# POOL's subtractions cut into pieces, one phase's weights loaded ahead of its tables, one spread a unit later

### Which function is being tuned?

```python
# first stack, each layer
proj = rms_norm(x, g) @ w_in            # 1024 -> 3584
x = x + concatenate([ret, da]) @ w_out
h = rms_norm(x, ffn_norm_g)
x = x + (silu(h @ w_gate) * (h @ w_up)) @ w_down      # 1024 -> 2816 -> 1024
# second stack, each layer
h = modulate(rmsnorm(x, g_attn), sh1, sc1)            # and the same for ctx
q, k, v = attn_inputs(h, w_in, gq, gk, n_kv)          # q, k: per-head rms norm
q, k = apply_rope(q, cos, sin), apply_rope(k, cos, sin)   # layer 1
x = x + gt1 * (sliding_window_attention(q, k, v, k_c, v_c, sink) @ w_out)
x = x + gt2 * conv_ffn(modulate(rmsnorm(x, g_ffn), sh2, sc2), w_up, conv_w, conv_b, w_down)
```

### Which lines change?

Four edits. POOL's w_lo subtraction is issued as 4 instructions of a quarter of the columns each (256 of 1024, or 352 of 1408), and the h_lo subtractions of norm and fin2 as pieces of 256 columns; the semaphore is raised by the last piece. In q's phase of banded attention the sync queue issues the first two pairs of weights (pair 0 has nothing else ahead of it in that phase) before it waits for the norm and loads the three tables, and the other two pairs after them. The spread matmuls of k's inverse roots move from tile 5 of q's first unit to tile 2 of its second unit. The first pair of ACT's glu loop is unrolled.

```diff
+PIECES = 4
@@ sync
                 if roped(ph):
+                    weights(dict(ph, pairs=(0, 2)))
                     sp.wait_ge(n_xn_ready, KT * ph["norm0"])
                     sp.dma_start(s_cos[:], d["rope"][0]).then_inc(tab["rope"], 16)
                     sp.dma_start(s_sin[:], d["rope"][1]).then_inc(tab["rope"], 16)
                     sp.dma_start(s_band[:], d["band"]).then_inc(tab["swa"], 16)
                 if "weight" in ph:
-                    weights(ph)
+                    weights(dict(ph, pairs=(2, 4)) if roped(ph) else ph)
@@ gpsimd, split
                         pool.wait_ge(w_hi_ready, i * 2 + (u0 + par + 1))
-                        pool.tensor_tensor(w_lo[par][:, 0:cols], w_raw[par][:, 0:cols],
-                                           w_hi[par][:, 0:cols].bitcast(F32), ALU.subtract).then_inc(w_lo_ready, 1)
+                        for frm in range(0, cols, cols // PIECES):
+                            piece = slice(frm, frm + cols // PIECES)
+                            last = pool.tensor_tensor(w_lo[par][:, piece], w_raw[par][:, piece],
+                                                      w_hi[par][:, piece].bitcast(F32), ALU.subtract)
+                        last.then_inc(w_lo_ready, 1)
@@ gpsimd, lo_tiles
-                    pool.tensor_tensor(h_lo[:, k, 0:T], source(k), h_hi[:, k, 0:T].bitcast(F32), ALU.subtract
-                                       ).then_inc(h_pool, 1)
+                    for frm in range(0, T, 2 * P):
+                        last = pool.tensor_tensor(h_lo[:, k, frm:frm + 2 * P], source(k)[:, frm:frm + 2 * P],
+                                                  h_hi[:, k, frm:frm + 2 * P].bitcast(F32), ALU.subtract)
+                    last.then_inc(h_pool, 1)
@@ tensor, normed_units
                     unit(ph, 0, 0, first, ends[0])
-                    unit(ph, 0, 1, first)
+                    unit(ph, 0, 1, first, ends[0])
@@
-                    if k == 5:
+                    if k == (KT + 2 if ph["T"] == T2 and n == 2 else 5):
                         head_casts(ph, n // 2 - 1)
@@ scalar, glu
-                units_of(ph, body)
+                units_of(ph, body, peel=1)
```

### Where does the old version spend its time?

The page is one execution under the profiler, slowest core; times in us unless marked ns, Lnnn a source line. Parts: engine busy times, 40 slices in busy tenths (PEclk is TensorE's granted clock), DMA queues, the critical chain, the costliest instruction groups (busy, mean ns, idle before and its releaser), DMA issues.

```text
span 3067.4 us, 46468 instructions
## 1 busy us (share of the span) xinstructions
PE 2981.4 (97%) x16904; PEld 2398.4 (78%) x16904; DVE 1585.0 (52%) x2527; ACT 1144.6 (37%) x1735; POOL 1053.2 (34%) x458
## 2 busy tenths in 40 slices
PE   8999999999999999999999999999999899999999
PEld 6866788887857788877886687888888777878887
DVE  5357654556357544554315746541553348566372
ACT  4264441223274442232226733321332227543232
POOL 3433444443433444442220023332223240244443
PEclk9999999999999999999999999999999899999999
DMA  4421343433411344431111111121111110122222
GB/s 165 142 102 38 127 151 124 147 132 104 164 60 56 125 146 131 146 124 49 48 65 42 53 42 55 62 69 56 67 64 66 56 62 8 38 86 95 91 97 101
DMA packets 78029, 272.75 MB, mean 89 GB/s; under 512 B 8160, under 2 KB 15328, under 8 KB 77792
## 3 DMA queue, kind: packets, MB, share of 16 engines
q1 hardware_dynamic: 76256, 267.09, 26.2%
q10 hardware_dynamic: 1664, 4.18, 0.4%
HBM read 269.14 MB, written 2.10 MB: 88 GB/s over the span
## 4 chain that ended last, share of the span: by engine, by line
PE 58%; issue 26%; POOL 8%; DVE 5%; ACT 2%; POOLq 0%; DMA 0%; ACTq 0%; DVEq 0%
PE ps L663 43%; POOL w_lo L556 7%; PE ps L701 4%; PE ps L1085 1%; PE ps L772 1%; PE ps L1067 1%; PE ps L814 1%; DVE s_s L2081 1%; PE ps L928 1%; PE ps L917 1%; DVE s_s L2071 1%; PE ps L952 1%; PE ps L909 1%; DVE h_lo L1701 1%; PE ps L827 1%
## 5 line engine op out<-in xcount | busy, mean ns | idle before, releaser
L556 POOL TENSOR_TENSOR w_lo<-w_raw,w_hi 128x1024 fp32r<-128x1024 f32 (+1 forms) x364 | 945.0, 2596 | 1533.6 <-ACT w_hi L1178 1533.6
L663 PE MATMUL ps<-h_hi,w_hi 128*128 128x512 f32 (+1 forms) x2816 | 953.2, 372 | 8.2 <-POOL w_lo L556 4.2
L663 PE MATMUL ps<-h_hi,w_lo 128*128 128x512 f32 (+1 forms) x2816 | 945.1, 369 | 0.0
L663 PE MATMUL ps<-h_lo,w_hi 128*128 128x512 f32 (+1 forms) x2816 | 944.1, 368 | 0.0
L1178 ACT ACTIVATE w_hi<-w_raw 128x1024 fp32r<-128x1024 f32 (+1 forms) x364 | 406.4, 1116 | 1352.0 <-PE ps L663 1229.4
L663 PEld LDWEIGHTS ps<-h_hi,w_hi 128*128 128x128 f32 x2816 | 489.4, 188 | 116.2 <-issue 12.9
L663 PEld LDWEIGHTS ps<-h_hi,w_lo 128*128 128x128 f32 x2816 | 489.1, 188 | 90.8
L663 PEld LDWEIGHTS ps<-h_lo,w_hi 128*128 128x128 f32 x2816 | 488.4, 188 | 89.4 <-issue 0.7
L1855 DVE TENSOR_SCALAR conv_y<-u_pad,small 128x770 f32<-128x770 f32 (+1 forms) x88 | 176.3, 2004 | 192.2 <-ACT u_pad L1371 192.0
L1808 DVE SCALAR_TENSOR_TENSOR xT<-ps,mod,xT 128x512 f32 (+1 forms) x72 | 45.4, 659 | 306.7 <-PE ps L663 259.9
L1634 DVE CUSTOM_DVE_ANT_0 mod_junk<-mod_w,silu_c 128x1024 f32<-128x1024 f32 x96 | 139.3, 1451 | 123.5 <-DMA mod_w<-w_mod_dram 121.6
(11 more groups left out here) (213 smaller groups left out, 3708.4 us busy)
## 6 DMA issues: line engine op xcount, KB each, us to landing
mod_w<-w_mod_dram SPq DMA_DIRECT2D x96, 512.0 KB, 3.5
w_raw<-w_gu_dram SPq DMA_DIRECT2D x88, 512.0 KB, 3.4
w_raw<-w_down_dram SPq DMA_DIRECT2D x64, 704.0 KB, 4.1
w_raw<-w_up_dram SPq DMA_DIRECT2D x88, 512.0 KB, 3.4
w_raw<-w_in_dram SPq DMA_DIRECT2D x56, 512.0 KB, 3.5
w_raw<-na_qkv_dram SPq DMA_DIRECT2D x24, 512.0 KB, 3.4
w_raw<-w_out_dram SPq DMA_DIRECT2D x16, 512.0 KB, 3.5
n_bias<-rpb_dram SPq DMA_DIRECT2D x24, 256.0 KB, 3.1
```

The source lines that it names most:

```text
L556: pool.tensor_tensor(w_lo[par][:, 0:cols], w_raw[par][:, 0:cols], w_hi[par][:, 0:cols].bitcast(F32), ALU.subtract).then_inc(w_lo_ready, 1)
L663: last = pe.matmul(acc[par][:, to:to + n], w[par][:, k * P:k * P + P], r[:, k, frm:frm + n], start=begin, stop=end)
```

### How fast was the old version?

| | |
|---|---|
| median of 3 runs | 3073.2 us (3066.57 to 3074.27) |
| the profiled execution | 3069.21 us, span 3067.4 us, mean granted clock 0.989 |
| PE busy | 2981.4 us (97%) |
| PEld busy (weight load, beside PE) | 2398.4 us (78%) |
| DVE busy | 1585.0 us (52%) |
| ACT busy | 1144.6 us (37%) |
| POOL busy | 1053.2 us (34%), of which w_lo 945.0 us in 364 instructions |
| PE's waits for w_lo at L663, whole span | 8.5 us in 9 waits, longest 3.6 us |

### Faster or slower?

The edit cost 2.1% of the run time.

| | us |
|---|---|
| kernel before, median of 4 runs | 3070.33 (3066.57 to 3074.27) |
| changed kernel, median of 4 runs | 3134.55 (3129.99 to 3138.36) |
| ratio to before, 95% interval | 1.0208, 1.0187 to 1.023 |
| span of the profiled execution | 3133.4, before 3067.4 |

The changed kernel is about 64 us slower. The forecast was slower by 15 us, with a range up to 3100 us: right side, a quarter of the size.

A forecast was written before the change was run, and what follows sets the result against it. The prediction took PE, busy for 97% of the span, to bound the kernel and summed 3073.2 + 19 (glu) + 2 (convolution) - 5.5 (banded layer) - 1 (norms) = 3088 us, range 3064 to 3100.

The forecast's parts named there:

- PE bounds the kernel, the glu stages are the tight place: Whole kernel: PE is busy 97% of the span, waiting 8.5 us for w_lo; only in glu is hiding w_lo tight.
- Next to no slack for par 0, a stall of about 0.43 us in each of 44 pairs: 19 us: Glu stages: slack 0.05 to 0.1 us after ACT's table load; three more POOL instructions add 0.5 us, costing 19 us.
- only as a gain for DVE: Norms and hand-overs: DVE, let in between pieces, finishes earlier while w_lo hardly grows; about 3062 us; faster by over 0.3%: 0.2.
- Unrolling glu's first pair is nothing: ACT's glu loop: unrolling its first pair was given no effect on the time.
- In most stages a longer w_lo hides: Most stages: w_hi and w_lo follow one unit's end and have the whole other unit; no cost put there.
- In the convolution stages of 512 columns, 2 us: Convolution stages, 22 pairs: a stall of 0 to 0.3 us is possible in each, put at 2 us more.
- The banded layer gives 5.5 us back: Banded layer: PE's 3.57 us wait for q's w_lo goes, and most of 2.01 us for k's roots; 5.5 us less.
- DVE's short waits at the norms are perhaps 1 us: Norms: DVE's short waits for POOL were put at perhaps 1 us less.

### Why was the prediction on the right side and far too small?

**The main cause.** The changed kernel is 64 us slower because w_lo, the low part of the weights that POOL makes, gives DVE a way in at each boundary once it is cut into four instructions. POOL and DVE exclude each other for the whole of these instructions. PE works through the units (128 output features each) in pairs, par 0 and par 1. In one pair of a glu stage, b_lo (the hidden tile's low part) and two modulation reductions of DVE fall between the pieces of par 1's w_lo, and it takes 5.26 us in place of 2.40. PE spends 5.45 us on the other unit; ACT's w_hi (1.06 us) and w_lo must fit in it, and no longer do: a pair takes 12.3 us in place of 10.9. With w_lo alone put back in one instruction the kernel took 3062.7 us; with the pieces alone on the kernel before, 3142.98 us; with four pieces and DVE's two reductions cut from 1024 to 64 columns in glu, 3078.52 us.

The Trainium skill, in "SBUF — State Buffer", section "Who interferes with whom", says that DVE and GpSimd (POOL) share one pair of SBUF ports under an exclusive lock: whichever issues first has it for its whole instruction, and a DVE instruction with two SBUF inputs contends with a GpSimd instruction that reads SBUF. The traces agree: b_lo took 2.32 us beside a whole w_lo, ending 0.55 us after it, and 0.69 us beside pieces; a w_lo piece took 1.7 us beside a reduction and 0.7 alone. The reduction has two inputs in SBUF, as the rule wants.

**"PE bounds the kernel, the glu stages are the tight place."** Right. Of the 66 us between the spans, the four glu stages hold 51.3, taken between the first and the last load of modulation weights in each.

**"Next to no slack for par 0, a stall of about 0.43 us in each of 44 pairs: 19 us."** This is the step that failed: the term was mis-sized, and sat on the wrong member of the pair. The fixed part was read well (forecast 0.5 us for three more instructions, measured 2.82 - 2.40 = 0.42). But it was added to w_lo as if DVE did not exist. DVE was idle beside par 0's w_lo, and it was par 1's, with DVE's three instructions beside it, that grew by 2.86 us. The stall was 1.4 us a pair; the four stretches between those loads hold ten of the eleven pairs of each stage. The rows for it were there: b_lo at 2.32 us, where its like takes 0.7, shows an exclusion, and the forecast named it, but only as a gain for DVE. Here, what DVE no longer waited, POOL did.

**"Unrolling glu's first pair is nothing."** Wrong in its mechanism. Par 0 was tight only because of a table load of 1.28 us before w_hi, in 20 of the 44 pairs and not in all; unrolling the first pair took that load out of the loops. So the stall forecast for par 0 could not come: with four pieces and DVE's reductions short, a glu pair took 10.9 us, as before. With the loads kept and w_lo in pieces, a pair took 12.32 us, so beside par 1's stall they were worth nothing that can be seen.

**"In most stages a longer w_lo hides."** Partly wrong. In the first stack DVE's reductions run beside w_lo in the projection and residual stages too; outside the four glu stretches 23 us were lost (the last pair of each glu stage among them), and none of it with w_lo in one instruction and the other edits kept: 922.4 us against 923.1 before. One such w_lo, of the output projection, took 4.94 us, and PE waited for it (rows of the changed kernel's timeline):

```profile
305.73 4.94 POOL L562 TENSOR_TENSOR w_lo<-w_raw,w_hi 128x256 fp32r<-128x256 f32 x4 [3.42 <-ACT w_hi L1187]
305.94 1.76 DVE L1643 CUSTOM_DVE_ANT_0 mod_junk<-mod_w,silu_c 128x1024 f32<-128x1024 f32 x1
...
310.80 0.49 PE L672 MATMUL ps<-h_hi,w_hi 128*128 128x512 f32 x1 [0.81 <-POOL w_lo L562]
```

**"In the convolution stages of 512 columns, 2 us."** The place was wrong. In these stages w_lo took 3.46 us and fitted; PE did not wait for it once it was under way. But from the banded layer's last projection to the first store 4.7 us were added, and PE's waits for w_lo there rose from 1.5 us in two to 4.8 us in five. Four of the five stand at the start of the down projections, whose w_lo has 1408 columns. Two of them waited 0.93 us where there was no wait before; the w_lo in question took 4.81 us beside DVE's convolution instructions, and 3.23 us before:

```profile
3061.98 4.81 POOL L562 TENSOR_TENSOR w_lo<-w_raw,w_hi 128x352 fp32r<-128x352 f32 x4 [2.31 <-ACT w_hi L1187]
...
3066.85 0.50 PE L710 MATMUL ps<-a_hi,w_hi 128*128 128x512 f32 x1 [0.93 <-POOL w_lo L562]
```

The three kernels with four pieces lost 3.9 to 4.7 us in this stretch, those with one or two pieces 0.8 and 1.1.

**"The banded layer gives 5.5 us back."** Right for the waits. The stretch took 8.9 us less, and 8.0 to 8.2 us less in the three other kernels that keep the reordered loads. PE's waits of 3.57 us for w_lo and 2.01 us for the inverse roots of k's norm went, and PE's idle time in the stretch fell by 5.3 us, as forecast. The other 3.6 us are PE busy for less time with the same 658 matmuls, at a mean granted clock of 0.97 of full speed in place of 0.93. How much of that belongs to the edit is not shown: with the pieces alone, and the loads in their old order, PE was busy for 107.86 us at a clock of 0.96. In the rows (window, length, busy time of PE, PEld, DVE, ACT, POOL, then the clock) before stands first, the changed kernel second.

```profile
2379.76:2500.46 120.70, 109.41 (x658) 86.82 (x657) 47.47 (x70) 30.88 (x42) 43.90 (x21) 0.93 0.19 62
2450.45:2562.26 111.81, 105.78 (x658) 84.36 (x657) 47.91 (x71) 31.07 (x42) 49.90 (x63) 0.97 0.20 67
```

**"DVE's short waits at the norms are perhaps 1 us."** Right for DVE, and outweighed by POOL: over the whole span PE's waits for DVE's part of h_lo (the activations' low part) at the norms fell from 4.9 to 3.2 us, and those for POOL's part, now in pieces, rose from 2.0 us in 7 to 5.5 us in 15. The 3.7 us that the second stack gave up to the banded layer are no such gain. PE was idle for 22.2 us of that stretch in both kernels; it was busy for 3.7 us less with the same 6417 matmuls, and over the six kernels that figure ranged from 993.4 to 999.0 us without an order that fits the edits.

### What carries over to other kernels?

Where two engines exclude each other for whole instructions, as POOL and DVE did here, the length of an instruction acts as a priority: the engine with the long ones is served, the other waits. Before cutting an engine's work into pieces, list what the other engine has ready in that stretch, add it to the cut one's time, and compare the sum with the slack of the next wait. The cost did not rise evenly with the number of pieces: the kernel took 3062.7 us with one, 3060.02 us with two and 3134.55 us with four.

### What did the runs show of the hardware that had not been expected?

- In the glu pairs looked at, POOL and DVE took turns: while both had work, each w_lo piece was followed by one DVE instruction and the other way round. Four pieces with three DVE instructions between them took 5.26 us, four alone 2.82 us. A DVE reduction over 64 columns still took 0.69 us beside a piece, about the 0.7 us that the piece itself takes alone.
- Unrolling the first iteration of the glu loop took a function table load of 1283 ns out of every further one: 20 such loads before ACT's w_hi and 20 before its Silu without it, none and 2 with it.
- Tiny DVE instructions pay too: the copy of two columns of modulation sums took 0.17 us in a glu pair before and 0.47 us after, where it ran beside the last w_lo piece.
